# A hybrid decoder trunk on 8 cores: sums of a chunk read first, 1/sqrt on ScalarE, keys ahead of queries, three split buffers and ten landing slots

### What is the reference?

```python
def conformer_conv(u, w_in, b_in, dw, ln_g, ln_b, w_out, b_out):
    a = u @ w_in + b_in                       # 1024 -> 2048
    a = a[..., :d] * jax.nn.sigmoid(a[..., d:])
    c = causal depthwise convolution of a, 31 taps
    c = jax.nn.silu(layer_norm(c, ln_g, ln_b))
    return c @ w_out + b_out

h = concatenate([meta, x])
h = h + conformer_conv(rms_norm(h, norm_mix[0]), ...)
h = h + swiglu(rms_norm(h, norm_ffn[0]), ...)            # (silu(u @ gate) * (u @ up)) @ down
k, v = split(rms_norm(h, kv_norm) @ w_kv)                # keys: RMS norm per head
q = rms_norm per head of (rms_norm(h, norm_mix[1]) @ w_q)
h = h + softmax over (16 meta keys, keys within 128 tokens, sink) @ v @ w_o
h = h + swiglu(rms_norm(h, norm_ffn[1]), ...)
```

### What does the change do?

- Constants: RAW 8 to 10, SPLIT 4 to 3, so AHEAD 3 to 2, and one turn less in the plan of the slots.
- Every root: ACT computes 1/sqrt directly (Abs_reciprocal_sqrt, with its own table) into `inv_buf`; DVE's reciprocals go, the three Newton steps stay.
- Norm of the convolution: the high half is a copy on ACT, one tile behind the Silu; the low half is a subtraction on DVE. POOL has no part in it. Of the w_lo of chunk 9, half is made ahead of the norm and half behind it; that of chunk 10 comes with the step behind.
- Gate and up: ACT copies both low sums first and then makes w_hi; DVE does both sums, both scalings and the product of the pair before, then w_lo.
- Attention: the key norm is done ahead of the stage copy of the queries. PE's slices of the values are 1, 1 and 6 instead of 2, 2, 2 and 2; the first four scores come ahead of the query norms; the first half of the probabilities ahead of the scaling of the values.

```diff
@@ -63,10 +63,10 @@
...
 CHUNKS = C_DN1 + FT // 2
-RAW = 8
-SPLIT = 4
+RAW = 10
+SPLIT = 3
 AHEAD = SPLIT - 1
@@ -89,7 +89,7 @@
...
     turns = [("product", c) for c in range(C_CO)] + [("split", c) for c in range(C_CO, LAST_SPLIT + 1)]
-    turns += [("halves", C_K - 2), ("halves", C_K - 1), ("hidden", C_K - 1), ("halves", C_K)]
+    turns += [("halves", C_K - 1), ("hidden", C_K - 1), ("halves", C_K)]
     turns += [("product", c) for c in range(C_Q, C_Q + 4)] + [("halves", C_V), ("act", C_V)]
@@ -307,6 +307,11 @@
...
             return buf[:, 0:ap.shape[1]]
+        def inverse_of(sums):
+            n = sums.shape[1]
+            return inv_buf[:, 2 * T2:2 * T2 + n] if n == UNITS else inv_buf[:, 0:n]
@@ -452,20 +457,20 @@
...
-            def root(i, dst, sums, eps, ready, count):
+            def inverse_root(sums, eps, ready, count):
                 act.wait_ge(ready, count)
-                act.activation(dst, sums, ACT.Sqrt, bias=eps).then_inc(root_ready, 1)
+                act.activation(inverse_of(sums), sums, ACT.Abs_reciprocal_sqrt, bias=eps).then_inc(root_ready, 1)
...
             act.wait_ge(preset, 3)
-            load_table(ACT.Sqrt)
+            load_table(ACT.Abs_reciprocal_sqrt)
             for half in range(2):
...
-            root(R_MIX0, rb[:, :], ps[:, 6, 0:T1], eps_d, x_sum, 1)
+            inverse_root(ps[:, 6, 0:T1], eps_d, x_sum, 1)
             load_table(ACT.Sigmoid)
@@ -503,22 +508,30 @@
...
                     splits += 1
-            load_table(ACT.Sqrt)
+            load_table(ACT.Abs_reciprocal_sqrt)
...
                 act.activation(u1[:, ks, 0:T2], conv[:, ks, 0:T2], ACT.Square).then_inc(csq_done, 1)
-            root(R_LN, rb[:, 0:T2], ps[:, 6, 0:T2], eps_d, var_done, 1)
+            inverse_root(ps[:, 6, 0:T2], eps_d, var_done, 1)
             load_table(ACT.Silu)
+            def conv_high(k):
+                act.wait_ge(u_done, k + 1)
+                act.activation(conv_hl[:, k, 0, :], ubuf[:, k % 4, :], ACT.Copy).then_inc(ahi_done, 1)
             for k in range(KT):
...
                                bias=col("ln_b", k)).then_inc(u_done, 1)
-            load_table(ACT.Sqrt)
+                if k >= 1:
+                    conv_high(k - 1)
+            conv_high(KT - 1)
+            load_table(ACT.Abs_reciprocal_sqrt)
             hi(C_CO + AHEAD)
@@ -542,8 +555,7 @@
...
                 low_half(O_GU0 + 2 * f)
-                if f == 0:
-                    low_half(O_GU0 + 1)
+                low_half(O_GU0 + 2 * f + 1)
                 hi(C_GU0 + f + AHEAD)
@@ -552,37 +564,36 @@
...
                 if f >= 1:
-                    low_half(O_GU0 + 2 * f + 1)
                     hid_high(f - 1)
...
                 if i == 0:
-                    load_table(ACT.Sqrt)
+                    load_table(ACT.Abs_reciprocal_sqrt)
                 for m in dn0_outs(i):
...
-            root(R_MIX1, rb[:, 0:T2], ps[:, 7, 0:T2], eps_d, h_sum, 2 * KT)
+            inverse_root(ps[:, 7, 0:T2], eps_d, h_sum, 2 * KT)
             for a in range(PAIRS):
...
             act.activation(k_sq[:, :, :], k_sb[:, :, :], ACT.Square).then_inc(ksq_done, 1)
-            root(R_K, k_r, ps[:, 6, 0:2 * T2], eps_dh, k_sums, PAIRS)
+            inverse_root(ps[:, 6, 0:2 * T2], eps_dh, k_sums, PAIRS)
             for a in range(PAIRS):
...
             act.activation(v_r[:, :], ps[0:KH, 2, UNITS:UNITS + 2], ACT.Copy).then_inc(vr_done, 1)
-            root(R_Q, q_r[:, :], ps[:, 2, 0:UNITS], eps_dh, q_sums, UNITS // 2 + 2)
+            inverse_root(ps[:, 2, 0:UNITS], eps_dh, q_sums, UNITS // 2 + 2)
             load_table(ACT.Exp)
...
                 act.wait_ge(m_step, 4 * (a + 1))
-                act.wait_ge(newton, 4 * (R_Q + 1))
+                act.wait_ge(newton, 3 * (R_Q + 1))
                 for u in range(PER * a, PER * (a + 1)):
@@ -634,12 +645,6 @@
...
         def _(pool):
-            def conv_low(k):
-                pool.wait_ge(ahi_done, k + 1)
-                pool.tensor_tensor(conv_hl[:, k, 1, :], ubuf[:, k % 4, :], conv_hl[:, k, 0, :].bitcast(F32),
-                                   ALU.subtract).then_inc(alo_done, 1)
             pool.memset(ones[:, :], 1.0).then_inc(preset, 1)
@@ -670,8 +675,6 @@
...
                 taps(ct)
-            for k in range(KT):
-                conv_low(k)
             for f in range(FT):
@@ -688,24 +691,26 @@
...
+            def lo_part(c, half):
+                at = half * CH // 2
+                dve.wait_ge(hi_done, c - C_CO + 1)
+                return dve.tensor_tensor(w_lo[:, slot(c), at:at + CH // 2], chunk(c)[:, at:at + CH // 2],
+                                         w_hi[:, slot(c), at:at + CH // 2].bitcast(F32), ALU.subtract)
             def rms(i, dst, sums, n):
+                t, inv = like(nt_buf, dst), inverse_of(sums)
                 dve.wait_ge(root_ready, i + 1)
-                dve.reciprocal(like(inv_buf, dst), dst).then_inc(newton, 1)
-                refine(i, dst, sums, n)
-            def refine(i, dst, sums, n):
-                t, inv = like(nt_buf, dst), like(inv_buf, dst)
-                dve.wait_ge(newton, 4 * i + 1)
                 dve.scalar_tensor_tensor(out=t, in0=sums, scalar=n * EPS, in1=inv, op0=ALU.add, op1=ALU.mult)\
                    .then_inc(newton, 1)
-                dve.wait_ge(newton, 4 * i + 2)
+                dve.wait_ge(newton, 3 * i + 1)
                 dve.scalar_tensor_tensor(out=t, in0=t, scalar=-0.5, in1=inv, op0=ALU.mult, op1=ALU.mult)\
                    .then_inc(newton, 1)
-                dve.wait_ge(newton, 4 * i + 3)
+                dve.wait_ge(newton, 3 * i + 2)
                 dve.scalar_tensor_tensor(out=dst, in0=t, scalar=1.5, in1=inv, op0=ALU.add, op1=ALU.mult)\
                    .then_inc(newton, 1)
-                dve.wait_ge(newton, 4 * i + 4)
+                dve.wait_ge(newton, 3 * i + 3)
@@ -851,20 +856,22 @@
...
                .then_inc(csq_added, 1)
-            lo(C_CO + 1)
+            lo_part(C_CO + 1, 0)
             rms(R_LN, rb[:, 0:T2], ps[:, 6, 0:T2], D)
...
-            def ln_high(k):
-                dve.wait_ge(u_done, k + 1)
-                dve.tensor_copy(conv_hl[:, k, 0, :], ubuf[:, k % 4, :]).then_inc(ahi_done, 1)
+            def conv_low(k):
+                dve.wait_ge(ahi_done, k + 1)
+                dve.tensor_tensor(conv_hl[:, k, 1, :], ubuf[:, k % 4, :], conv_hl[:, k, 0, :].bitcast(F32),
+                                  ALU.subtract).then_inc(alo_done, 1)
             for k in range(KT):
                 dve.tensor_tensor(conv[:, k, 0:T2], conv[:, k, 0:T2], rb[:, 0:T2], ALU.mult).then_inc(ln_mul, 1)
-                if k >= 2:
-                    ln_high(k - 2)
-            ln_high(KT - 2)
-            ln_high(KT - 1)
-            lo(C_CO + 2)
+                if k >= 3:
+                    conv_low(k - 3)
+            for k in range(KT - 3, KT):
+                conv_low(k)
+            lo_part(C_CO + 1, 1).then_inc(lo_done, 1)
@@ -911,14 +918,14 @@
...
                     gate_sum(f)
+                    up_sum(f)
                 dve.wait_ge(gs_sum, f + 1)
                 dve.tensor_tensor(gs[:, :], gs[:, :], rb[:, 0:T2], ALU.mult).then_inc(gs_done, 1)
-                lo(C_GU0 + f + AHEAD)
+                dve.wait_ge(us_sum, f + 1)
+                dve.tensor_tensor(hm[:, f % 3, :], hm[:, f % 3, :], rb[:, 0:T2], ALU.mult).then_inc(us_done, 1)
                 if f >= 1:
                     hid_product(f - 1)
-                    up_sum(f)
-                dve.wait_ge(us_sum, f + 1)
-                dve.tensor_tensor(hm[:, f % 3, :], hm[:, f % 3, :], rb[:, 0:T2], ALU.mult).then_inc(us_done, 1)
+                lo(C_GU0 + f + AHEAD)
             hid_product(FT - 1)
@@ -958,18 +965,14 @@
...
-            to_stage(S_Q)
-            dve.wait_ge(root_ready, R_K + 1)
-            dve.reciprocal(inv_buf[:, 0:T2], k_r[:, 0:T2]).then_inc(k_inverse, 1)
-            q_scaled(0)
-            q_scaled(1)
-            dve.reciprocal(inv_buf[:, T2:2 * T2], k_r[:, T2:2 * T2]).then_inc(newton, 1)
-            dve.wait_ge(k_inverse, 1)
-            refine(R_K, k_r, ps[:, 6, 0:2 * T2], DH)
+            rms(R_K, k_r, ps[:, 6, 0:2 * T2], DH)
             dve.wait_ge(ksq_done, 1)
...
                .then_inc(kt_done, 1)
+            to_stage(S_Q)
+            q_scaled(0)
+            q_scaled(1)
@@ -1009,12 +1012,12 @@
...
+            probabilities(0)
             dve.wait_ge(products, CHUNK_END[C_V])
...
                    .then_inc(v_done, 1)
-            probabilities(0)
             probabilities(1)
@@ -1302,16 +1305,17 @@
...
             pe.wait_ge(k_copied, PAIRS)
-            values_product(range(0, 2))
+            values_product(range(0, 1))
             turn_stage(S_Q)
-            values_product(range(2, 4))
+            values_product(range(1, 2))
+            pe.wait_ge(q_copied, 1)
+            pe.wait_ge(kt_done, 1)
+            for u in range(PER):
+                scores(u)
             q_norm_sums()
```

(7 more changed lines are left out.)

6 lines of the change are left out of this document (3 added, 3 removed).

### What did one profiled run look like?

One profiled execution on the slowest core, in us unless ns is written; L12 is line 12 of the kernel. 1 busy time (PEld: TensorE's weight loads), 2 busy tenths in 40 slices (PEclk: granted clock), 3 DMA queues, 4 the chain that ended last, 5 costly groups with the idle time before them and its releaser, 6 DMA issues.

```text
span 423.6 us, 5985 instructions; the slowest of 8 cores (413.7 to 423.6 us)
## 1 busy us (share of the span) xinstructions
PE 401.8 (95%) x2230; PEld 337.9 (80%) x2230; DVE 271.2 (64%) x524; ACT 192.5 (45%) x357; POOL 82.2 (19%) x127
## 2 busy tenths in 40 slices
PE   5799999999699999999999999999999798999996
PEld 5699999999599999999999998899985672433432
DVE  2689999999846787777777776576644642112301
ACT  3147889925524755555555555536311360100000
POOL 2048788930800001111111111000000000000000
PEclk9588888888768888899999999999999699999999
DMA  7998434305132555555655665765699999999990
GB/s 210 325 340 302 156 101 169 129 2 198 58 142 101 198 198 200 198 200 198 206 201 207 218 218 181 252 214 193 220 299 339 335 338 348 340 352 348 338 318 25
DMA packets 13565, 94.41 MB, mean 223 GB/s; under 512 B 1504, under 2 KB 1888, under 8 KB 2272
## 3 DMA queue, kind: packets, MB, share of 16 engines
q1 hardware_dynamic: 13248, 93.73, 64.5%
q10 hardware_dynamic: 288, 0.30, 0.3%
HBM read 93.77 MB, written 0.26 MB: 222 GB/s over the span
## 4 chain that ended last, share of the span: by engine, by line
PE 55%; issue 13%; ACT 12%; DVE 12%; POOL 5%; DMA 2%; DVEq 0%; ACTq 0%; POOLq 0%
PE ps L1215 16%; PE ps L1100 16%; PE ps L1101 7%; ACT w_hi L431 7%; PE ps L1132 6%; PE ps L1121 2%; POOL acc_p L664 2%; ACT prod L497 2%; PE ps L1099 2%; DMA par<-parameters 2%; POOL conv_hl L640 1%; DVE hm L890 1%; DVE w_lo L688 1%; ACT diag L501 1%; PE ps L1098 1%
## 5 line engine op out<-in xcount | busy, mean ns | idle before, releaser
L688 DVE TENSOR_TENSOR w_lo<-raw,w_hi 128x2048 fp32r<-128x2048 f32 x39 | 89.7, 2302 | 39.0 <-ACT w_hi L431 39.0
L1100 PE MATMUL ps<-act_hl,w_hi 128*128 128x416 f32 x322 | 104.8, 382 | 0.0
L1101 PE MATMUL ps<-act_hl,w_lo 128*128 128x208 f32 x322 | 85.4, 265 | 0.0
L431 ACT ACTIVATE w_hi<-raw 128x2048 fp32r<-128x2048 f32 x39 | 74.1, 1903 | 0.7 <-PE ps L1101 0.7
L1101 PEld LDWEIGHTS ps<-act_hl,w_lo 128*128 128x128 f32 x322 | 65.1, 202 | 0.1
L1100 PEld LDWEIGHTS ps<-act_hl,w_hi 128*128 128x128 f32 x322 | 64.0, 199 | 1.1 <-issue 0.9
L1132 PE MATMUL ps<-u,raw 128*128 128x238 f32 x256 | 63.7, 423 | 0.0
L1132 PEld LDWEIGHTS ps<-u,raw 128*128 128x128 f32 x256 | 57.9, 226 | 5.9
L1100 PE MATMUL ps<-hid,w_hi 128*128 128x416 f32 x168 | 51.9, 372 | 0.0
L811 DVE SCALAR_TENSOR_TENSOR ps<-apad,par,ps 128x238 f32<-128x238 f32 x112 | 43.8, 457 | 0.0
L1101 PE MATMUL ps<-hid,w_lo 128*128 128x208 f32 x168 | 43.6, 259 | 0.0
(11 more groups left out here) (169 smaller groups left out, 582.8 us busy)
## 6 DMA issues: line engine op xcount, KB each, us to landing
raw<-w_ffn_gu SPq DMA_DIRECT2D x30, 1024.0 KB, 5.0
raw<-w_ffn_down SPq DMA_DIRECT2D x15, 1024.0 KB, 4.9
raw_w<-w_ffn_gu SPq DMA_DIRECT2D x10, 1024.0 KB, 16.1
raw<-w_conv_in SPq DMA_DIRECT2D x8, 1024.0 KB, 19.7
raw_w<-w_ffn_down SPq DMA_DIRECT2D x5, 1024.0 KB, 24.6
raw<-w_conv_out SPq DMA_DIRECT2D x4, 1024.0 KB, 6.9
raw<-w_queries SPq DMA_DIRECT2D x4, 1024.0 KB, 5.6
raw<-w_attn_out SPq DMA_DIRECT2D x4, 1024.0 KB, 6.0
```

The source lines that it names most:

```text
L431: act.activation(w_hi[:, slot(c), :], chunk(c), ACT.Copy).then_inc(hi_done, 1)
L688: dve.tensor_tensor(w_lo[:, slot(c), :], chunk(c), w_hi[:, slot(c), :].bitcast(F32), ALU.subtract).then_inc(lo_done, 1)
L1100: pe.matmul(*whole, start=first, stop=False)
L1101: return pe.matmul(*small, start=False, stop=False)
```

### How fast was the old version?

| | us |
|---|---|
| median of 3 runs | 430.71 (428.45 to 447.89) |
| the profiled execution | 425.41 |
| its span, slowest core (core 4) | 423.6 |
| the spans of all cores | 413.7 to 423.6 |
| busy on core 4: PE, DVE, ACT, POOL | 401.8, 271.2, 192.5, 82.2 |

### What was expected?

TensorE, busy 95% of the span, was taken as the bound, with pauses left in the convolution norm and key/query path. Terms summed to -12.2 us, with 0.3 for late landings -11.9: 418.8 us, range 413 to 426.

### Did it help?

New time over old: 0.9685, so faster.

The changed kernel takes 415.77 us in the median of its runs (415.07 to 416.17), against 429.63 for the kernel before in the same comparison; the ratio is 0.9685, with a 95% interval of 0.9644 to 0.9725. It is 13.9 us faster, where 11.9 were forecast (418.8 us). The ratios leave out executions in which one die ran longer at a lower clock than the other, and where nearly all executions on a chip are of that kind, medians are given without an interval.

A forecast was written before the change was run, and what follows sets the result against it.

The forecast's parts named there:

- Term 1: Convolution norm: low halves from POOL to DVE, high halves on ACT; 7.1 us gained, bounds 5.5 and 7.5.
- Term 2: MIX0 and FFN0 at the front: removing the other reciprocals gains 0, since PE's work covers them.
- ring of three: Three split buffers: ACT's chunk copy starts one pair later; 4.57 us chain fits 4.82 us pair; gate/up +0.3 us.
- Term 3: Three split buffers: +0.3 us for gate/up, 0 +- 0.5 for down, 0.3 gained in the tap stage.
- the wait for the hidden half: Down products of layer 0: PE's 0.8 us wait for the last hidden half mostly goes.
- The part on POOL: Gate/up: POOL's hidden-half subtraction falls inside a w_lo and waits, w_lo keeps its 2.29 us; costed at 0.
- Term 4: Key and query path: scores 5.8 us earlier, first transposes 6.1; taken as 6.0 us gained, lower bound 4.7.
- Term 5: Tail weights: last landing about 2 us earlier, slack 5 + 2 = 7 us; gain 0, no loss.
- wrong altogether: Sign against the whole prediction: TensorE's clock in the middle differs from before.
- rival E: More gain: tap stage gives its whole 0.7 us and the clock recovers earlier; 414 to 416 us; chance 0.12.
- Rival C: 0.81 clock holds to the end of the down products as PE pauses less; +22 us, 441 us; chance 0.04.

The follow-up runs named there:

- both parts back: Changed kernel with low halves back on POOL, high halves on DVE, four split buffers, eight landing slots, whole w_lo: 406.44 us against 402.98 for the changed kernel.

### Why the prediction came out as it did

**Term 1 (low halves, -7.1).** Right in mechanism and size for its stage: -7.4 at the assumed clock, the last low half at 108.4 us against 108.6. Wrong as to whose it is: with w_lo halved and the next one not yet due, the block is gone without the move as well, as the run with the low halves back on POOL showed. At full clock 2.2 us are given back in pairs 3 and 4, which I had put at 0.1 each. My own figures gave more: a chain of 6.3 us against 4.8 + 0.85 for a pair with its sums is 0.65 us too long. And the block had hidden two w_lo.

**Term 2 (other reciprocals at the front, 0).** Missed: with the ring of three the reciprocal of FFN0 costs some 1.1 us, and the reciprocals 0.5 us in pairs 3 and 4. The earlier trace rows showed no wait there; that the ring of four hid it with one chunk more in hand is likely, but no run took the reciprocals out of the kernel before.

**Term 3 (ring of three, +0.3; order of the sums, not priced).** Two steps failed. The order of the sums I didn't cost at all. The pair of 4.82 us in the earlier trace rows came from core 4 at 202 us, shortly after the clock had risen at 184, when the engines were still ahead from the slow stretch. Core 0 of the same trace had 5.06 at the same time, and core 4 itself had 5.06 in its last three pairs, from 237 us on. So the term was worth 6.7 us on a full-clock core. The ring I had at +0.3; it costs 3.4 us on a full-clock core (195.7 - 192.3), and about 0.5 on a slow one. On a slow core the order of the sums gives 0.8 (the run with it undone) and the ring takes 0.5, so they nearly cancel, which is why the sum of the forecast held. In the down products the wait for the hidden half went, as foretold: -0.9 where I had put 0.

The part on POOL held: a hidden low half takes 2.21 us instead of 0.70, w_lo keeps 2.29, and nobody waits but one weight load of TensorE (0.4 us). The Trainium skill (GPSIMD Engine Reference, Specifications) has the two engines contend when a VectorE instruction reads two inputs from SBUF; the rows agree for GpSimd, which stood still behind a w_lo under way. On VectorE's side they show no loss in gate and up (2.29 us), and a loss in the norm, where a w_lo met GpSimd already under way (2.72 us in the earlier trace rows and again with both parts back).

**Term 4 (keys ahead of queries, -6.0).** -5.8 for the scores and -6.4 for the transposes on the slow core, as forecast. But it is chiefly the reciprocals' doing: put back alone they make the transposes 3.3 us later, and with the half clock 8; the order put back alone makes them 0.7 later. I had put both under one name, the order, and never split them.

**Term 5 (landing slots, slack 7 us).** Missed. I reckoned 5 us of slack, and two more from the slots. From the last packet of weights (413.25 us on core 4) to the start of the last chunk there are 4.1. The two more didn't come: on core 4 the last landing stayed 98.4 to 98.5 us behind the keys product, and over eight cores it averages 97.4 and 97.5 us in two traces of the changed kernel, 98.6 and 98.7 with four split buffers and eight slots. What can't be saved behind the landing is 6.6 us. The limit was 3.8 us, below the 6.0 of term 4, and the rest grew by 2.7 us.

**The clock.** The prediction said that it would be wrong altogether if TensorE's clock in the middle differed from before. In the profiled run it did: 0.81 ended at 80 us instead of 184. Only rival E (414 to 416 us, 0.12) had a clock that recovers earlier, and by a few us, not by 100; the measured 415.77 lies in its band and just below that of the forecast (416 to 421). The forecast came out close all the same, because the tail took back 9 us (91.9 us from the transposes to the end against 82.9): some 6 of them by 0.81, since the changed kernel at full clock needs 85.6 to 85.8 there, the others by term 5. Nor does this pattern belong to the kernel: on a second chip the same kernel had 0.81 until 184 us, on a third none. Rival C (0.81 up to the end of the down products) stands in none of the traces. The Trainium skill (TensorE: Matmul & The Clock Gate, on the peak-current limiter) says that the 13/16 level holds while the load lasts; no trace here agrees, as it ended at 80 or 184 us with TensorE busy all the while (4.00 of 4 us on either side of 80, 8.00 of 8 on either side of 184), and in the tail it came and went, for 35 us at most.

So 418.8 against 415.77 us is near for a mixed reason, in part by luck: the sum was right at the clock assumed (-12.2 against -11.9) through errors that cancel: the tail took 2.4 us more than reckoned, and the stages ahead of it gave 2.7 us more.

### What carries over to other kernels?

Look for loops across engines by the period, not by the waits: put the length of one turn beside what the bounding engine needs at each clock that it is granted, and take it on every kind of core, late in the stage. A slow clock hides such loops. And before pricing a gain near the end, take the stretch from where the transfers run back to back to the last landing, and what must follow it: nothing saved inside can beat that sum. Here that left 3.8 us of the 6 that term 4 had gained.

### What did the hardware show that I had not expected?

- The 0.81 level of the same kernel on three chips: cores 2 to 7 at 0.81 until 184 us on one, only until 80 us and again in the tail on another, nowhere in the profiled run of the third (402.7 us there, 413.9 and 415.8 on the others). On that third chip pairs of cores sometimes fell to 0.81 for the last 75 us, which costs 8 us.
- A pause of TensorE of 2.18 us ahead of the queries' turn was followed by 10 us at half clock on three cores of a run and by none on five.
- GpSimd's subtraction of 0.70 us, begun 0.57 us into a VectorE subtraction of 2.29 us, ends 0.5 us behind it: 2.21 us in 21 of 22 cases, 0.64 us in the one that met none.
